# A hybrid decoder layer on eight cores: the first stage's tiles and decays placed between the first units' stages

## The edit

The turning, scaling and copying of the 16 tiles, and the decays in four blocks of four tiles, become generators that `play` merges with the units. `FIRST(t)` and `DECAY(b)` give their places: tiles 0 to 3 stand ahead of unit 0, the later ones between the stages of units 0 and 1, and the last block of decays in unit 2. Unit n of head 0 waits for the tiles and decays of its own block. The root of each tile moves from ScalarE (Ln, Exp) to GpSimd (a power of -0.5). The memory of x's tiles, `hb` and `nwb` is shared with `mixT`, which the units fill later; two banks of PSUM that the scan uses hold the turned tiles, and a third the decays. The eight small VectorE operations per decay step become one broadcast operation per block, and the decays go out to DRAM block by block.

```diff
+def FIRST(t):
+    return 3.4 * t - 16.0
+def DECAY(b):
+    return FIRST(4 * b + 3) + 6.0
...
 # sync engine
-            for t in range(NXT):
+            for t in range(4):
                 sp.dma_start(out=xt[t][:], in_=x_d[tok(t), :]).then_inc(x_in[t], 16)
...
+            for t in range(4, NXT):          # behind the small constants
+                sp.dma_start(out=xt[t][:], in_=x_d[tok(t), :]).then_inc(x_in[t], 16)
+            def tile(t):
+                yield FIRST(t - NXT) + 2.8
                 sp.wait_ge(hb_ok, t - NXT + 1)
                 sp.dma_start(out=xt[t % NXT][:], in_=x_d[tok(t), :]).then_inc(x_in[t % NXT], 16)
+            def decays_out(b):
+                yield DECAY(b) + 5.2
+                sp.wait_ge(gt_ok, b + 1)
+                sp.dma_start(out=scr_g[b].rearrange("n (t k) -> (n t) k", t=4), in_=gT[:]).then_inc(g_out, 16)
...
 # GpSimd
+            def roots_in(t):
+                yield FIRST(t) + 1.2
+                pool.wait_ge(sq1_ok, t + 1)
+                own.up(pool.tensor_scalar(out=st1[:, t, 1:2], in0=st1[:, t, 0:1], scalar1=1.0 / D, scalar2=EPS, op0=ALU.mult,
+                                          op1=ALU.add))
+                own.wait(pool)
+                pool.tensor_tensor(out=st1[:, t, 3:4], in0=st1[:, t, 1:2], in1=mhalf[:], op=ALU.pow).then_inc(rs1_ok, 1)
...
 # TensorE
+            def turn(t):
+                yield FIRST(t) + 3.4
+                pv = PB[5 + t % 2][:, :].bitcast(BF16)
                 pe.wait_ge(hb_ok, t + 1)
...
+            def decays(b):
+                for j in range(4):
+                    t = 4 * b + j
+                    yield DECAY(b) + 0.1 * j
...
+                    pe.wait_ge(hTa_ok, t + 1)
+                    pe.wait_ge(hTd_ok, t + 1)
+                    for c in range(8):
+                        i = pe.matmul(PB[7][:, j * 16:(j + 1) * 16], lhsT=hT[:, c, tok(t)], rhs=wsm[:, c, :],
+                                      start=(c == 0), stop=(c == 7))
+                i.then_inc(bg_mm, 1)
+                yield DECAY(b) + 3.2
...
+                pe.wait_ge(g3_ok, b + 1)
+                g3f = g3[:, b, :, :].rearrange("p h t -> p (h t)")
+                pe.matmul(PB[7][:, 64:96], lhsT=ltri[:], rhs=g3f, start=True, stop=True)
+                pe.matmul(PB[7][:, 96:128], lhsT=ones[:], rhs=g3f, start=True, stop=True).then_inc(gc_mm, 1)
+                yield DECAY(b) + 4.3
+                pe.wait_ge(gc_ok, 2 * b + 2)
...
+                pe.transpose(out=PB[7][0:32, 128:256], in_=gcb[:], identity=ident[:]).then_inc(gt_mm, 1)
...
 # project(n), projection "k" of head 0
+                                pe.wait_ge(hTa_ok, 4 * tb + 4)
+                                pe.wait_ge(hTd_ok, 4 * tb + 4)
...
-            play(decays(), *[f(n) for n in range(NU) for f in (project, gram, invert, scan, norms)],
+            play(*[turn(t) for t in range(NT)], *[decays(b) for b in range(4)],
+                 *[f(n) for n in range(NU) for f in (project, gram, invert, scan, norms)],
                  *[conv_block(m) for m in range(32)])
```

More of the change, by code:

```diff
@@ L172, in build_nc @@
     hT = sb("hT", [128, 8, L], BF16)
+    xt = [sbe(f"xt{i}", [128, D]) for i in range(NXT)]
+    nwb = sbe("nwb", [128, D])
+    hb = [sbe(f"hb{i}", [128, D], BF16) for i in range(2)]
+    esE.close()
     mixT = sb("mixT", [128, 8, L], BF16)
@@ L203, in build_nc @@
     Ec = sbd("Ec", [128, 512])
[L205 to L214, removed]
     kq = sbg("kq", [128, 6, 512], F32R)
@@ L244, in build_nc @@
     Sst = [sbg(f"S{i}", [128, 128], F32R) for i in range(2)]
+    junk = sbe("junk", [128, D], BF16)
+    bg = sbe("bg", [128, NT, 16])
+    tmpa = sbe("tmpa", [128, 4, 8, 4])
+    tmpb = sbe("tmpb", [128, 4, 8, 4])
+    g3 = sbe("g3", [128, 4, 8, 4])
+    gT = sbe("gT", [32, 128])
+    gcb = sbe("gcb", [128, 32])
+    esE.close()
     o2 = sbg("o2", [128, 512], F32R)
@@ L280, in build_nc @@
     idb_ok, idr_ok, ones_ok, onesr_ok, ea_ok = (sem(n) for n in ("idb_ok", "idr_ok", "ones_ok", "onesr_ok", "ea_ok"))
[L282 to L286, removed]
+    sq1_ok, rs1_ok, hb_ok, hp_full, hTa_ok, hTd_ok = (
+        sem(n) for n in ("sq1_ok", "rs1_ok", "hb_ok", "hp_full", "hTa_ok", "hTd_ok"))
+    bg_mm, bg_ok, beta_ok, dt_ok, sp_ok, g3_ok, gc_mm, gc_ok, gcs_ok, gt_mm, gt_ok, ec_all, nec_ok, dl_ok, ed_all = (
+        sem(n) for n in ("bg_mm", "bg_ok", "beta_ok", "dt_ok", "sp_ok", "g3_ok", "gc_mm", "gc_ok", "gcs_ok", "gt_mm", "gt_ok",
                          "ec_all", "nec_ok", "dl_ok", "ed_all"))
@@ L411, in blocks @@
                 sp.dma_start(out=UVc[:].rearrange("p t u b -> p t (u b)"), in_=rows).then_inc(uv_in, 16)
-            play(*[f(n) for n in range(NU) for f in (decay_rows, blocks)])
+            play(*[tile(t) for t in range(NXT, NT)], *[decays_out(b) for b in range(4)],
+                 *[f(n) for n in range(NU) for f in (decay_rows, blocks)])
             sp.wait_ge(mix_ok, NU)
@@ L516, in _, with first_taps @@
                 load_w(0, quarter)
[L517 to L521, removed]
+            def roots_in(t):
[5 more added lines that the diff above has]
+                pool.tensor_tensor(out=st1[:, t, 3:4], in0=st1[:, t, 1:2], in1=mhalf[:], op=ALU.pow).then_inc(rs1_ok, 1)
+            def first_taps():
+                pool.wait_ge(id_in, 16)
+                for i, s in enumerate("kqv"):
+                    yield -4.0 + 3.4 * i
+                    if i == 0:
+                        pool.wait_ge(c_sp, N_SP)
+                    taps(0, s)
+                    pool.memset(xp[s][:, 0:3].bitcast(F32), 0.0).then_inc(tail_ok, 1)
             def wo_load(q4):
@@ L551, in conv @@
                 pool.tensor_tensor(out=mixC[c][:, blk(tb)], in0=acc3[a][:], in1=szc[a][:], op=ALU.mult).then_inc(mixc_ok, 1)
-            play(*[wo_load(q4) for q4 in range(4)], *[f(n) for n in range(NU) for f in (heads, weights, gram, parts, decayed)],
+            play(first_taps(), *[roots_in(t) for t in range(NT)], *[wo_load(q4) for q4 in range(4)], *[f(n) for n in range(NU) for f in (heads, weights, gram, parts, decayed)],
                  *[conv(m) for m in range(32)])
@@ L559, in _ @@
             pe.wait_ge(idb_ok, 1)
-            for t in range(NT):
-                pv = PB[t % 2][:, :].bitcast(BF16)
+            pe.wait_ge(idr_ok, 1)
+            def turn(t):
+                yield FIRST(t) + 3.4
+                pv = PB[5 + t % 2][:, :].bitcast(BF16)
                 pe.wait_ge(hb_ok, t + 1)
@@ L568, in _ @@
                 i.then_inc(hp_full, 1)
[L570 to L590, removed]
+            def decays(b):
+                for j in range(4):
+                    t = 4 * b + j
+                    yield DECAY(b) + 0.1 * j
+                    if t == 0:
+                        pe.wait_ge(c_pool, N_POOL)
+                    if b and j == 0:
+                        pe.wait_ge(bg_ok, b)
+                    pe.wait_ge(hTa_ok, t + 1)
[5 more added lines that the diff above has]
+                yield DECAY(b) + 3.2
+                if b == 0:
+                    pe.wait_ge(c_sp, N_SP)
+                    pe.wait_ge(ones_ok, 1)
+                else:
+                    pe.wait_ge(gc_ok, 2 * b)
+                pe.wait_ge(g3_ok, b + 1)
[4 more added lines that the diff above has]
+                pe.wait_ge(gc_ok, 2 * b + 2)
+                if b:
+                    pe.wait_ge(gt_ok, b)
+                pe.transpose(out=PB[7][0:32, 128:256], in_=gcb[:], identity=ident[:]).then_inc(gt_mm, 1)
@@ L603, in projection @@
                                 pe.wait_ge(w_in[hd % 2], 64 * (hd // 2 + 1))
+                            if s == "k" and hd == 0:
+                                pe.wait_ge(hTa_ok, 4 * tb + 4)
+                                pe.wait_ge(hTd_ok, 4 * tb + 4)
                             wait_free(pe, key)
@@ L731, in scan @@
                             pe.wait_ge(read[7], n)
+                        else:
+                            pe.wait_ge(gt_ok, 4)
                     pe.matmul(PB[7][:, tok(j)], lhsT=s[:], rhs=qc[n % 3][:, tok(j)], start=True, stop=False)
@@ L783, in _, with tile @@
             own = Count(own_act)
-            def squares(t):
+            def tile(t):
+                yield FIRST(t)
+                if t:
+                    act.wait_ge(sq1_ok, t)
                 act.wait_ge(x_in[t % NXT], 16 * (t // NXT + 1))
                 act.activation(out=junk[:], in_=xt[t % NXT][:], func=AF.Square, accum_out=st1[:, t, 0:1]).then_inc(sq1_ok, 1)
[L789 to L792, removed]
@@ L794, in turned_in @@
-            def turned_in(t):
-                pv = PB[t % 2][:, :].bitcast(BF16).rearrange("p (c n) -> p c n", c=8)
+                yield FIRST(t) + 4.6
+                pv = PB[5 + t % 2][:, :].bitcast(BF16).rearrange("p (c n) -> p c n", c=8)
                 act.wait_ge(hp_full, t + 1)
                 act.copy(out=hT[:, 0:4, tok(t)], in_=pv[:, 0:4, :]).then_inc(hTa_ok, 1)
[L799 to L831, removed]
+            def decays(b):
```

(103 more changed lines are left out.)

18 lines of the change are left out of this document (9 added, 9 removed).

## What the kernel has to compute

```python
h = rmsnorm(x, norm_in_w)                      # over 1024 channels of each token
proj = h @ w_in
qkv, z_g, b_g, a_g, gate_b, gate_c, h_c, z_c = jnp.split(proj, split_at, axis=-1)
qkv = jax.nn.silu(causal_depthwise_conv(qkv, conv_qkv_w))
...
beta = jax.nn.sigmoid(b_g)
g = -jnp.exp(A_log) * jax.nn.softplus(a_g + dt_bias)
o = gated_delta_rule_chunked(q, k, v, g, beta)  # 8 heads; cumulative g inside a chunk
o = rmsnorm(o, gdn_norm_w) * jax.nn.silu(z_g)
y_c = gate_b * (causal_depthwise_conv(gate_c * h_c, conv_w) + conv_b) * jax.nn.silu(z_c)
return rmsnorm(x + jnp.concatenate([o, y_c], axis=-1) @ w_out, final_norm_w)
```

## Baseline

| what | us |
|---|---|
| time, median of 3 (1058.37 to 1147.69) | 1059.99 |
| the profiled execution: its time | 1062.71 |
| the profiled execution: span of the slowest core | 1061.2 |
| TensorE (PE) busy | 949.4 (89%) |
| GpSimd (POOL) busy | 586.7 (55%) |
| ScalarE (ACT) busy | 591.8 (56%) |
| VectorE (DVE) busy | 562.8 (53%) |

### One profiled run, no edit

How to read it: one execution, slowest core, us unless ns; L and a number is a source line. 1 busy time by engine, 2 the same in 40 slices (tenths; PEclk the granted TensorE clock), 3 DMA queues, 4 the chain that set the end, 5 groups by cost and what they waited for, 6 DMA issues and landing times.

```text
span 1061.2 us, 22767 instructions; the slowest of 8 cores (1048.4 to 1061.2 us)
## 1 busy us (share of the span) xinstructions
PE 949.4 (89%) x5445; PEld 618.6 (58%) x5445; DVE 562.8 (53%) x1414; ACT 591.8 (56%) x1128; POOL 586.7 (55%) x1434
## 2 busy tenths in 40 slices
PE   1268799999999999999999899999999999999997
PEld 0244577677677677767777677776544444444443
DVE  2444456566556556556556556665544544434343
ACT  4555476776776776776776776775542222222221
POOL 1204777677786687787787677775355454320000
PEclk9999799999999999999999999999999999999999
DMA  8702222232232222222232222231257553004442
GB/s 204 194 28 43 50 51 47 44 55 50 44 57 37 54 46 48 54 50 45 53 56 45 47 51 43 53 55 19 40 124 113 72 75 56 1 1 159 159 159 100
DMA packets 86494, 71.22 MB, mean 67 GB/s; under 512 B 39232, under 2 KB 72800, under 8 KB 86368
## 3 DMA queue, kind: packets, MB, share of 16 engines
q1 hardware_dynamic: 65808, 48.75, 17.5%
q0 software_dynamic: 20560, 21.01, 14.2%
HBM read 71.80 MB, written 18.94 MB: 86 GB/s over the span
## 4 chain that ended last, share of the span: by engine, by line
PE 63%; DVE 9%; issue 8%; DMA 8%; ACT 5%; POOL 4%; SPq 2%; DVEq 0%; ACTq 0%; POOLq 0%
PE p_pb L759 20%; PE p_pb L777 10%; PE p_pb L605 9%; PE p_pb L671 8%; PE p_pb L618 5%; PE p_pb L631 3%; DMA s_Grow<-scr_g 3%; DVE s_td L1084 3%; DVE s_Xf L1040 2%; DMA s_Xb<-scr_x 2%; DMA scr_x<-s_Xf 2%; POOL s_UVb L500 2%; SPq L371 1%; PE p_pb L643 1%; POOL s_tw L497 1%
## 5 line engine op out<-in xcount | busy, mean ns | idle before, releaser
L759 PE MATMUL p_pb<-s_hT,s_wbuf 128*128 128x512 bf16 x1024 | 229.5, 380 | 0.0
L605 PE MATMUL p_pb<-s_hT,s_wbuf 128*128 128x512 bf16 x768 | 225.1, 390 | 0.6 <-DVE s_AQ L1063 0.6
L497 POOL TENSOR_TENSOR s_tw<-s_Xb,s_UVb 32x15 f32<-32x15 f32 (+7 forms) x480 | 144.0, 300 | 86.2 <-DMA s_Xb<-scr_x 33.1
L500 POOL TENSOR_TENSOR s_UVb<-s_UVb,s_tw 32x15 f32<-32x15 f32 (+7 forms) x480 | 151.6, 316 | 70.0 <-POOL s_tw L497 1.9
L759 PEld LDWEIGHTS p_pb<-s_hT,s_wbuf 128*128 128x128 bf16 x1024 | 96.9, 98 | 111.5 <-issue 0.8
L547 POOL TENSOR_TENSOR s_acc<-s_Bsb,s_acc 128x512 f32<-128x512 f32 x32 | 40.5, 1266 | 109.6 <-DVE s_xp L1164 109.6
L605 PEld LDWEIGHTS p_pb<-s_hT,s_wbuf 128*128 128x128 bf16 x768 | 62.8, 99 | 47.8 <-issue 9.1
L1096 DVE TENSOR_TENSOR s_UV<-s_UVc,s_diagm 128x512 fp32r<-128x512 f32 x64 | 43.3, 717 | 53.7 <-DMA s_UVc<-scr_uv 53.3
L631 PE MATMUL p_pb<-s_hT,s_wbuf 128*128 128x512 bf16 x256 | 70.4, 384 | 0.0
L1111 DVE TENSOR_TENSOR s_W<-s_W,p_pb 128x512 fp32r<-128x512 f32 x64 | 44.0, 688 | 47.9 <-PE p_pb L671 47.3
L1148 DVE TENSOR_TENSOR s_xp<-p_pb,s_Csb 128x512 f32<-128x512 f32 x32 | 22.1, 692 | 85.0 <-PE p_pb L759 82.4
(11 more groups left out here) (161 smaller groups left out, 2263.9 us busy)
## 6 DMA issues: line engine op xcount, KB each, us to landing
s_wbuf<-wsg POOLq DMA_DIRECT2D x64, 256.0 KB, 5.6
s_xt<-x SPq DMA_DIRECT2D x16, 512.0 KB, 10.6
s_Grow<-scr_g SPq DMA_DIRECT2D x32, 256.0 KB, 3.9
scr_x<-s_Xf SPq DMA_DIRECT2D x32, 256.0 KB, 2.4
s_xr<-x SPq DMA_DIRECT2D x16, 512.0 KB, 4.2
y<-s_yt SPq DMA_DIRECT2D x16, 512.0 KB, 2.9
s_wo<-wout POOLq DMA_DIRECT2D x4, 1024.0 KB, 14.5
scr_uv<-s_UVb SPq DMA_DIRECT2D x32, 64.0 KB, 1.7
```

Source lines behind the costliest of these rows:

```text
L497: own.up(pool.tensor_tensor(out=tw[:, 0:i, i:16], in0=x[:, 0:i, i:i + 1].to_broadcast([32, i, 16 - i]), in1=u[:, i:i + 1, i:16].to_broadca ...
L500: own.up(pool.tensor_tensor(out=u[:, 0:i, i:16], in0=u[:, 0:i, i:16], in1=tw[:, 0:i, i:16], op=ALU.subtract))
L605: i = pe.matmul(bank(key)[:, :], lhsT=w[:, c, col[s]:col[s] + 128], rhs=hT[:, c, blk(tb)], start=(c == 0), stop=(c == 7))
L759: i = pe.matmul(bank(key)[:, :], lhsT=wbuf[g % 2][:, ch, col:col + 128], rhs=hT[:, ch, blk(tb)], start=(ch == 0), stop=(ch == 7))
```

## Timing with the edit

Change in run time: +0.39%.

The change gains nothing. In executions side by side the changed kernel took 1065.85 us and the kernel before 1061.81 us, a ratio of 1.0039 with a 95% interval of 1.0021 to 1.0058: slower by some 4 us. The profiled execution has a span of 1060.3 us.

The account below looks back on a forecast made before the run. TensorE was taken to bound the kernel: 23 us less idle time at the start, some 8 us of moved work filling idle time, and 8 us of new waits against it, summed to 23 us gained, or 1037 us (1023 to 1052).

Parts of the forecast that it names:

- The earlier start: Ahead of unit 0: its first projection starts at about 30 us, TensorE's idle time falls from 48 to 25 us, 23 us gained.
- The work moved among the units: Among the units: 15 us of turning and small projections moved, some 8 us filling idle TensorE, against 8 us of new waits.
- The rival, the decays' chain: At three later decay blocks: TensorE stands still 10.2 us each, 31 us lost against 23 gained, 1068 us; no separate chance.

## Looking back

### Why the prediction was wrong

**Where the earlier start went.** 1037 us had been forecast, with a range of 1023 to 1052 us. The main cause is shown: the later tiles and decay blocks, standing in the fixed orders between the stages of units 0 to 3, cost as much as the earlier start gained. Unit 0's first projection started 36.0 us earlier, but from there to the turning of unit 4's keys, behind which both kernels go at about one pace, the changed kernel took 127.2 us instead of 88.5 us, 38.7 us longer. With tiles 4 to 15 left out the kernel took 1035.4 us, and with the later decay blocks left out as well 1024.5 us, against 1065.9 us with both and 1061.8 us for the kernel before the change. By ratios that is about 31 us for the tiles and 11 us for the decays, work that any form must do included. With both left out the stretch was 93.8 us.

**The earlier start: right, in part by luck.** Unit 0 was to start at about 30 us instead of 67.9 us. It started at 31.9 us. TensorE's idle time ahead of it fell by 20.3 us, where 23 us had been forecast. The size came near with a wait in it that had not been counted: ScalarE stood 6.4 us at the load of tile 4 ahead of its copy of tile 3, and without the later tiles unit 0 started at 27.1 us.

**The work moved among the units: wrong, and this is the step that failed.** TensorE's idle time was to rise by some 8 us of new waits, for the decay blocks, for table changes on ScalarE and for GpSimd's roots, and as many of the idle time that was already there were to be filled. Instead the idle time between unit 0's first projection and unit 4's keys rose from 16.8 to 36.6 us, so that on balance nothing was filled; 21.5 us of it are waits for scaled tiles, which VectorE makes, and 7.7 us waits for a block's decays (`g`, ahead of their cumulation). Up to unit 4's keys TensorE was also busy 3.2 us longer, at a mean granted clock of 0.87 against 0.92 in units 0 to 3. 20.3 less 19.8 less 3.2 leaves 2.7 us lost, and these are the parts of the 2.75 us by which unit 4's keys came later (159.14 us instead of 156.39 us). The prediction counted work and idle time and asked whether the work would fit; it did not follow the chain of a tile through four in-order queues.

**What makes those waits.** A tile goes from ScalarE (squares) to GpSimd (root) to VectorE (scaling) to TensorE (turning); then ScalarE copies one half, and after it VectorE the other. The link that holds is on VectorE. In the kernel before, VectorE scaled tile t + 1 ahead of its copy of tile t; in the new order it copies tile t first, so the scaling of a tile waits until the tile before is turned and copied by both engines. The squares and the roots are not what it waits for: from 33 us on VectorE waited 0.2 us for roots and 26.0 us for ScalarE's copies. With everything put ahead of unit 0 and this order kept, a tile took 4.0 us instead of 2.4 us, unit 0 started at 86.6 us and the kernel took 1078.8 us; with a third buffer for scaled tiles, and the squares, roots and scaling moved 1 to 5 units of order earlier, it took 1068.3 us. The same move made to the changed kernel itself brought it from 1065.9 to 1055.5 us: VectorE's waits for ScalarE's copies fell to 8.9 us, TensorE's waits for scaled tiles from 21.5 to 0.5 us, and 9.7 us came back as waits for the copies. That the place of the scaling is what counted in this move is read from the traces; no run moved it alone. Among the units each engine's part of the loop also stands behind unit work: in one wait of TensorE, 4.9 us long, ScalarE copied a tile 3.9 us after it was turned, with two table loads ahead of the copy. How much of the 21.5 us comes from that was not measured.

**The rival, the decays' chain: near in time, by another way.** TensorE was to stand still 10.2 us for each of three later decay blocks, 31 us in all, and the time was to be 1068 us. The time came out near this, but TensorE waited only 7.7 us for the decays ahead of their cumulation. The later blocks cost about 11 us, and, with the later tiles out of the way, as busy time of TensorE and not as idle time. The tiles, to which the rival gave no wait, cost about 31 us.

**The decays' trip through DRAM: not the main cause.** It shows in the trace ahead of TensorE's longest wait (VectorE 3.0 us, TensorE 5.9 us). With the rows read from a constant the kernel took 1064.0 us, 3 us less, with intervals that overlap; other waits for tiles took the place of those. With tiles 4 to 15 left out VectorE waited 20.2 us for these rows; what they cost there was not tested by itself.

**What stays open.** The granted clock was lower in the stretches where work was interleaved, 0.85 to 0.88, and 0.91 to 0.92 where it was not. The direct price is small: up to unit 4's keys TensorE was busy 3.2 us longer in all, and the decays' products in more and smaller pieces are part of that. Whether the lower clock also lengthened waits is not known. Of the idle time, the move with more lead took back 8.7 us (36.6 to 28.0 us); where the rest comes from was not taken apart, and what ScalarE's 17 table loads in this stretch are worth was not tested. The run without the later tiles also left out their loads.

The Trainium skill, "Perfetto Trace Analysis", section Optimization Strategy, says that where a kernel has several regimes with different contended engines, interleaving them may improve it. Here two such regimes were interleaved (TensorE was busy 19.7 of 67.9 us in the first, beside a DMA share of 0.62, and 71.7 of 88.5 us in the second), and the result was slower by a ratio of 1.0039. With more lead for the tile's chain the ratio was 0.9958, so the advice is borne out only with that condition, and by little.

### What to carry to other kernels

Work moved into another stage's idle time brings its dependency chain with it, and in fixed in-order queues every wait of that chain becomes a wait of everything behind it on that engine. Before merging two streams, write down for each engine in which order the steps of neighbouring items stand, follow the loop from one item to the next, and keep at least the lead that the separate stage had. Here the scaling of a tile came to stand behind the copy of the tile before, and a tile took 4.0 us instead of 2.4 us even with no unit work between. To price such a move, compare idle time by stretch between two marks of the work, not busy time over the span: the shares of the whole (TensorE 89% and 90%) showed nothing.

### What the runs showed of the hardware that had not been expected

That ScalarE would switch its function table more often had been counted on. It loaded a table 17 times, 1.283 us each, from 31.9 to 159.1 us, against 11 times from 67.9 to 156.4 us, since one convolution's Silu at a time stands between pieces of the decays. The prediction had put no price on a switch by itself. Timeline of ScalarE in the changed kernel:

```profile
80.98 0.20 ACT L866 COPY s_bg<-p_pb 128x64 f32<-128x64 f32 x1
81.21 1.28 ACT L914 ACT_TABLE_LOAD   x1
82.50 0.60 ACT L914 ACTIVATE s_kq<-p_pb 128x512 fp32r<-128x512 f32 x1
83.12 1.28 ACT L869 ACT_TABLE_LOAD   x1
```

From the end of one operation to the start of the next a switch takes 1.3 us here (81.18 to 82.50). The Trainium skill, "ScalarE: Activation LUTs", section What ACT_TABLE_LOAD costs, gives about 1283 ns for the load, with which this trace agrees, and 1380 ns more for a drain, 2.66 us in all; these rows have no room for the drain, and the measurement decides.

GpSimd's root of a tile, a multiply and add and then a power on 128 values, took 0.55 us for the power and 0.2 to 0.8 us for the first step (0.19 us in the median). The load of a unit's decays took 4.5 us in the median, and the first 6.4 us (from 43.83 us on), when x's tiles were being loaded beside it.
